# Background matmul steps of a recurrence dealt out by a table of rounds, three more columns beside it, and two banks from the last column on

### Which function is being tuned?

```python
def second_block(x, ...):
    hn = rms_norm(x, norm_mix[l])
    proj = jnp.einsum('bsd,dn->bsn', hn, w_in[l])
    p_rwkv, p_pool, p_att, p_gate = jnp.split(proj, split_at, axis=-1)
    p_rwkv = centred_token_shift(p_rwkv, ...)
    y_a, _ = rwkv7_bidir(p_rwkv, hn, ...)      # the recurrence
    y_b = multiscale_pool(p_pool, ...)
    y_c = gqa_axial(p_att, ...)
    gates = jax.nn.sigmoid(p_gate).reshape(B, S, N_BRANCH, D)
    merged = (gates[:, :, 0] * (y_a @ w_branch_rwkv[l]) + gates[:, :, 1] * (y_b @ w_branch_pool[l])
              + gates[:, :, 2] * (y_c @ w_branch_attn[l]))
    x = x + merged @ w_out[l]
    return rms_norm(x + expert_choice_ffn(rms_norm(x, norm_ffn[l]), ...), norm_final)

def rwkv7_bidir(p, ...):
    ...
    def step(state, inp):                      # once per token, in both directions
        r_t, w_t, k_t, v_t, kk_t, a_t = inp
        sa = jnp.einsum('dbhij,dbhj->dbhi', state, -kk_t)
        state = (state * w_t[..., None, :] + sa[..., :, None] * (kk_t * a_t)[..., None, :]
                 + v_t[..., :, None] * k_t[..., None, :])
        return state, jnp.einsum('dbhij,dbhj->dbhi', state, r_t)
    ...
```

### Which lines change?

The number of steps at each place is read from tables: one row of 24 rounds for each pair, and lists for the head, the places ahead of the products, and the tail. Three more gate columns stand beside the recurrence (21, that is 168 steps), of which the tables place 167. From column 17 on the columns alternate between banks 6 and 7; column 17 waits for the copy of the last pair's flips out of bank 6. One transposition behind the recurrence writes bank 5 in the place of bank 6. Two gate buffers change places, and the attention rounds hold 7 and 6 steps in the place of 8 and 8.

```diff
-FIRST, LAST = 3, 2
-AHEAD_OF_PRODUCTS, START, EVERY = 4, 4, 2
+FIRST_FILLS, START = (4, 4, 4, 4), 4
+AHEAD_FILLS = (0, 4, 8, 8)
+ROUND_FILLS = (
+    (0, 1, 0, 1, 0, 1, 0, 1, 0, 1, 0, 1, 0, 3, 3, 1, 0, 2, 0, 1, 0, 4, 0, 0),
+    (0, 3, 2, 1, 0, 1, 0, 1, 0, 1, 1, 1, 0, 5, 0, 2, 0, 1, 0, 1, 0, 4, 0, 0),
+    (0, 4, 2, 1, 0, 1, 0, 1, 0, 1, 1, 1, 0, 5, 0, 2, 1, 2, 0, 1, 1, 4, 0, 0),
+    (0, 1) * 12,
+)
+TAIL_AHEAD, TAIL_FILLS = 3, (3, 3) + (2,) * 11
-AT_NORM, AT_SCORES, AT_KEYS = 20, 8, 8
+AT_NORM, AT_SCORES, AT_KEYS = 20, 7, 6
-N_BESIDE = 10 + N_EARLY + 2
+N_BESIDE = 10 + N_EARLY + 5
+TWO_BANKS = 16
 ...
 def fill_bank(i):
-    return 6 if i > N_BESIDE and i % 2 else 7
+    return 6 if i >= TWO_BANKS and i % 2 else 7
 ...
 class Beside:
     def __call__(self):
-        if self.round % EVERY == EVERY - 1:
-            self.fill(1)
+        self.fill(self.fills[self.round])
         steps(self.gen, share(self.round, ROUNDS, self.n))
 ...
-        for j in range(24 - N_EARLY):
+        for j in (0, 1, 2, 4, 5, 3, *range(6, 24 - N_EARLY)):
             self.gates.append(area[:, keep + j * T:keep + (j + 1) * T])
 ...
 def tensor_program(e, m, s, feed):
 ...
-            elif i <= N_BESIDE:
+            elif i <= TWO_BANKS:
                 e.wait_ge(s.fill_out, i)
             else:
                 e.wait_ge(s.fill_out, i - 1)
-                e.wait_ge(s.qk_a, QK_A["v"])
+                e.wait_ge(s.bc_tok, KR)
 ...
     def invert(ct, un, between):
-        if ct:
-            fill(AHEAD_OF_PRODUCTS)
+        fill(AHEAD_FILLS[ct])
 ...
-    for _ in first:
-        fill(FIRST)
+    for i, _ in enumerate(first):
+        fill(FIRST_FILLS[i])
 ...
-    for _ in tail:
-        fill(LAST)
+    fill(TAIL_AHEAD)
+    for i, _ in enumerate(tail):
+        fill(TAIL_FILLS[i])
     fill(fill.left)
     fill.left = (34 - N_BESIDE) * KD + 2 * KD * KR
 ...
-        ins = flip(B[6][:, j * P:(j + 1) * P], m.att[:, 5, j * P:(j + 1) * P])
+        ins = flip(B[5][:, j * P:(j + 1) * P], m.att[:, 5, j * P:(j + 1) * P])
 ...
 def scalar_program(e, m, s, dram):
 ...
-                if 10 + N_EARLY <= i < N_BESIDE:
+                if i - 10 - N_EARLY in (0, 1, 2):
                     e.wait_ge(s.rwkv_out, i - 9 - N_EARLY)
```

More of the change, by code:

```diff
@@ L316, in __init__ @@
     def __init__(self, fill, ct, tail, ahead):
-        self.fill, self.gen, self.round = fill, itertools.chain(tail, ahead), 0
+        self.fill, self.gen, self.fills, self.round = fill, itertools.chain(tail, ahead), ROUND_FILLS[ct], 0
         self.n = FINISH_STEPS * (ct > 0) + PREPARE_STEPS * (ct + 1 < KR)
     def __call__(self):
-        if self.round % EVERY == EVERY - 1:
-            self.fill(1)
+        self.fill(self.fills[self.round])
         steps(self.gen, share(self.round, ROUNDS, self.n))
@@ L1996, in scalar_program @@
     e.wait_ge(s.qk_pe, QK_PE["v"] + 1)
-    act(m.vtok, B[6][:, 0:T], ACT.Copy).then_inc(s.qk_a, 1)
+    act(m.vtok, B[5][:, 0:T], ACT.Copy).then_inc(s.qk_a, 1)
     e.wait_ge(s.qk_v, QK_V["var"] + 3)
```

### Where does the old version spend its time?

The page is one execution under the profiler, slowest core; times in us unless marked ns, Lnnn a source line. Parts: engine busy times, 40 slices in busy tenths (PEclk is TensorE's granted clock), DMA queues, the critical chain, the costliest instruction groups (busy, mean ns, idle before and its releaser), DMA issues.

```text
span 1579.0 us, 29179 instructions
## 1 busy us (share of the span) xinstructions
PE 1395.1 (88%) x12700; PEld 1095.7 (69%) x12700; DVE 801.3 (51%) x1745; ACT 288.9 (18%) x704; POOL 71.1 (5%) x97
## 2 busy tenths in 40 slices
PE   8999999999999999999898999999986666666664
PEld 7778999997789999987666778888752232233222
DVE  6896999887659987466665533243210000000001
ACT  2452000002320010013433432221200000000001
POOL 0240000000000000011101103000000000000000
PEclk9999999999999999999999999999997797788778
DMA  9984568769627644442000013339899999999997
GB/s 396 382 322 160 221 240 319 294 233 421 252 81 270 254 163 163 162 156 108 29 29 29 29 50 111 134 107 385 332 418 420 420 420 419 420 420 419 419 419 294
DMA packets 58080, 407.55 MB, mean 258 GB/s; under 512 B 6232, under 2 KB 8536, under 8 KB 9312
## 3 DMA queue, kind: packets, MB, share of 16 engines
q1 hardware_dynamic: 52976, 383.01, 60.8%
q10 hardware_dynamic: 4976, 22.66, 3.6%
HBM read 404.59 MB, written 1.06 MB: 257 GB/s over the span
## 4 chain that ended last, share of the span: by engine, by line
PE 58%; DMA 24%; DVE 12%; ACT 2%; SPq 2%; issue 1%; POOL 1%; POOLq 0%; ACTq 0%; DVEq 0%
PE bank L670 57%; DMA arena<-weights 14%; DMA weight_ring<-weights 9%; DVE arena L2111 3%; DVE arena L2117 2%; DMA residual_T<-weights 2%; ACT arena L1654 2%; SPq L3051 1%; DVE arena L2139 1%; DVE weight_ring L2139 1%; PE bank L677 1%; DVE arena L2291 1%; DVE normed_T L2117 1%; POOL arena L2955 1%; DVE arena L2114 1%
## 5 line engine op out<-in xcount | busy, mean ns | idle before, releaser
L670 PE MATMUL bank<-arena 64*64 64x64 f32 (+6 forms) x6534 | 539.4, 302 | 74.0 <-DMA arena<-weights 50.5
L670 PEld LDWEIGHTS bank<-arena 64*64 64x64 f32 (+4 forms) x6534 | 418.4, 157 | 180.7 <-DMA arena<-weights 64.4
L670 PE MATMUL bank<-normed_T,weight_ring 128*128 128x256 f32 (+1 forms) x1680 | 355.3, 351 | 3.6 <-ACT arena L1654 2.4
L670 PEld LDWEIGHTS bank<-normed_T,weight_ring 128*128 128x128 f32 x1680 | 281.2, 191 | 39.8 <-ACT arena L1654 5.0
L670 PE MATMUL bank<-arena,weight_ring 128*128 128x256 f32 (+2 forms) x1468 | 285.4, 336 | 1.7 <-DVE arena L2117 1.6
L1654 ACT ACTIVATE arena<-bank 128x256 f32<-128x256 f32 (+3 forms) x320 | 115.4, 367 | 900.2 <-PE bank L670 549.5
L670 PEld LDWEIGHTS bank<-arena,weight_ring 128*128 128x128 f32 x1468 | 240.3, 191 | 27.7 <-issue 4.6
L2117 DVE SCALAR_TENSOR_TENSOR ies_modulation_rows_rstd<-ies_modulation_rows_rstd,bank 128x256 f32<-128x256 f32 x32 | 13.5, 421 | 275.7 <-ACT ies_modulation_rows_rstd L1654 150.1
L670 PE MATMUL bank<-normed_T,arena 128*128 128x128 f32 (+2 forms) x626 | 116.1, 335 | 6.9 <-DMA normed_T<-weights 4.8
L2111 DVE TENSOR_TENSOR arena<-bank,arena 128x256 f32<-128x256 f32 (+2 forms) x225 | 89.1, 418 | 54.1 <-PE bank L670 41.0
L670 PEld LDWEIGHTS bank<-normed_T,arena 128*128 128x128 f32 (+1 forms) x626 | 91.7, 185 | 16.3 <-DMA normed_T<-weights 5.1
(11 more groups left out here) (165 smaller groups left out, 756.1 us busy)
## 6 DMA issues: line engine op xcount, KB each, us to landing
weight_ring<-weights SPq DMA_DIRECT2D x198, 1024.0 KB, 7.0
arena<-weights SPq DMA_DIRECT2D x151, 1024.0 KB, 26.8
arena<-weights ACTq DMA_DIRECT2D x14, 1024.0 KB, 19.0
normed_T<-weights SPq DMA_DIRECT2D x7, 1024.0 KB, 27.7
residual_T<-weights SPq DMA_DIRECT2D x7, 1024.0 KB, 27.9
arena<-packed ACTq DMA_DIRECT2D x1, 2785.5 KB
arena<-bias_by_distance ACTq DMA_DIRECT2D x2, 1024.0 KB, 10.8
arena<-x SPq DMA_DIRECT2D x1, 1024.0 KB, 4.9
```

Of the source, the lines that this page charges most:

```text
L670: return e.matmul(out, lhsT, rhs, start=start, stop=stop, skip_group_check=True)
```

### How long did it take before?

| | |
|---|---|
| median of 3 runs | 1577.63 us |
| profiled execution, its own time | 1580.84 us |
| its span | 1579.0 us |
| TensorE (PE) busy | 1395.1 us, 88% |
| VectorE (DVE) busy | 801.3 us, 51% |
| ScalarE (ACT) busy | 288.9 us, 18% |
| DMA | 407.55 MB, mean 258 GB/s |

### Did it help?

Faster: a run takes 1.2% less time than it did.

The changed kernel takes 1559.05 us in the median of 4 runs (1558.05 to 1560.74), the kernel before beside it 1579.06 us: a ratio of 0.9875, with a 95% interval of 0.9862 to 0.9888, that is some 18 to 22 us saved.

The account below looks back on a forecast made before the run. TensorE was taken as the recurrence's fullest engine, losing time to in-order waits and clock falls. Hidden waits of 10 us, 4 us of clock and 1.5 us of copy waits made about 15.5 us saved: 1562 us, range 1552 to 1573.

Parts of the forecast that it names:

- 53 steps move into the recurrence: Recurrence: 30 steps come from the run behind it, 24 from attention, one is left; about 0.45 us each.
- the steps return only in part in the recurrence: Recurrence: only what doesn't fit TensorE's waits returns; 10 of 17 us of waits taken as hidden.
- The clock: Recurrence: three falls after waits, about 3 us each; two of them go in part, saving 4 us.
- The second bank: Run behind the recurrence: alternating banks removes waits for ScalarE's copy, saving 1.5 us.
- an earlier end of attention moves the end one for one: Experts' loads at 420 GB/s are issued behind attention, so its earlier end moves the kernel's end nearly one for one.
- 24 us leave the stretch behind: Full stretch behind the recurrence: TensorE has hardly an idle microsecond there, so moving steps out saves about 24 us.
- the way to a slower kernel: Bursts ahead of small matmuls VectorE needs: 24 us return, waits stay, attention gives back half; about 1588 us; slower had 0.07.

Follow-up runs that it names:

- the other six kernels: The kernel before (1579.06 us); old deal (1580.27), plus round-13 bursts (1579.03), plus four-step shift (1572.07); changed kernel shifted one step (1571.73), without round-13 bursts (1572.79).
- Without the burst about round 13: Against the changed kernel, 13 steps in rounds 13 and 14 of pair 0 and round 13 of pairs 1 and 2 go behind the recurrence; 1572.79 us.

### Why was the prediction right, and where it was thin?

The forecast was a sum: no work disappears, 53 steps move into the recurrence, and what is saved is 10 us of its waits, 4 us of the clock's falls and 1.5 us of waits for ScalarE's copy. That made 15.5 us and 1562 us; measured were 20.0 us and 1559.05 us.

**The main cause.** The changed kernel does 44 more background steps between the start of the first head pair's rounds and that of the fourth's, 19 us of work at 0.43 us a step, in 1.9 us less than before. They stand in TensorE's waits, and no column of 8 steps ends inside one of their bursts. From the rounds of pair 0 to the end of the run behind the recurrence, waits fell from 18.6 to 4.0 us, and the time that the clock's falls took from 10.3 to 0. With the steps dealt as before and everything else of the change the kernel took 1580.27 us, with the new table 1559.05. In the two of these pairs that show no fall of the clock under either deal, 28 more steps, 12.0 us of work, took 3.1 us more, and waits fell by 9.7 us: so the steps do hide in the waits with no help from the clock.

**That the steps return only in part in the recurrence** was right, and better than forecast. The forecast took 10 us of 17 as hidden and held against it that a burst of 5 steps is longer than the longest wait (2.3 us against 1.8) and that short waits get whole steps. Those 17 us, the waits for VectorE between 670 and 940 us, shrank to 1.1; with the waits for ScalarE, which grew from 0.9 to 2.1, 14.7 us of 18.1 went. The steps ahead of the products and the bursts of 3 and 4 stand where shorter waits were. Where the steps stand counts: as many of them dealt evenly over the rounds gave 1571.66 us.

**The clock** was forecast at 4 us, two of three falls in part. All three are gone, and they took 10.3 us of granted clock. Two pairs that had the same steps with and without a fall differ by 1.2 and 2.9 us, so by an estimate from these three were worth some 4 to 9 us in time. That they went because the waits were filled isn't shown by an experiment of its own. What the profiles show is that the changed kernel has no wait over 0.8 us in the recurrence and no fall, that the even deal has waits up to 1.5 us and no fall, and that the other six kernels have waits of 1.7 us or more and one to three falls each, though not behind each such wait. How much of the gain is the clock's was not isolated by a run.

**The second bank** was forecast at 1.5 us, by the waits for ScalarE's copy in the run behind the recurrence. They are gone (1.9 us there before), but so is that run: one of its 30 steps is left. With the steps dealt as before, two banks and 54 steps in that run, the copy cost 0.47 us at each of the three columns' ends there that still had one bank, and nothing in the 40 steps behind them. So the alternation does save such waits; that kernel, with the thinner attention, was no faster even so (1580.27 us, beside 1578.46 of the kernel before). Whether the new table needs the second bank no run shows.

**That an earlier end of attention moves the end one for one** was right: the attention branch's long run of matmuls begins 21.06 us earlier and the span is 21.0 shorter.

**That 24 us leave the stretch behind** was a little too much: the attention lost 24 steps, 10.4 us, but got only 7.7 us shorter. 1.6 us of the rest are new waits for VectorE, which the fuller rounds before did not have; 1.1 us is not explained. This give-back stood in the forecast only as part of the way to a slower kernel. The 1588 us there don't follow from its own terms: with 24 us back in the recurrence, 13.6 us out of the run (30 steps) and half of the attention's 10.9 us, the sum is about 1583.

**The step that was missing** is where columns end. The forecast compared the places of the bursts with the places of the waits, and nothing else. That the number fits is luck in this, since the table that it was made for lets no column end inside a burst there. With the same places and one step fewer in the head the columns end one step later, the waits for ScalarE's copy rise from 2.1 to 12.6 us, and the kernel takes 1571.73 us, so some 60% of the gain is lost. A burst that a column's end cuts waits for ScalarE's copy, and in ScalarE's order that copy stands behind another that itself waits 3.88 us for VectorE, whose delay the burst was to cover. And bursts of 5 and 6 steps at the longest waits alone, with all else dealt as before, gave nothing (1579.03 us) as long as columns ended inside them, and 7.0 us (1572.07) once four more steps in the head had shifted the columns' ends behind them; 3.3 us of that is the waiting of the two cut bursts of 5. For a table with the columns one step off the forecast's sum would have been the same, about 1562 us, and some 10 us too low.

The Trainium skill (Perfetto Trace Analysis, "Matmuls") asks that independent matmul groups rotate through different banks of PSUM, so that the copy out of one passes under the next. The runs agree in the small, with 0.47 us at a column's end from one bank. What they add is that one bank is nearly enough where other work between two columns covers the copy: the changed kernel has its first 17 columns in one bank and 2.1 us of waits for the copy between 670 and 940 us.

### What carries over to other kernels?

Work dealt into an in-order engine's waits costs little only as long as it depends on nothing that the wait is for; here 12.0 us of it took 3.1 us. Look at each burst's own buffer: where it changes bank, who empties it, and what that engine has ahead of it in its order. Then count steps, not only places, since a step added anywhere shifts the ends of all later groups; and when a part of such a table is tested alone, keep the count.

### What did the runs show of the hardware that was not expected?

Falls of the clock differ between executions with the same waits: three in the profile before, one in the kernel with the steps dealt as before at the same places. Nor does a fall stand behind the longest wait alone. Two of the three before came behind waits of 1.77 and 1.78 us; that of pair 0 began at 761 us, behind two shorter waits close together:

```profile
758.15 0.68 PE L670 MATMUL bank<-arena 64*64 64x64 f32 x16 [0.81 <-DVE arena L2111]
760.04 0.68 PE L670 MATMUL bank<-arena 64*64 64x64 f32 x16 [1.21 <-DVE arena L2111]
```

Without the burst about round 13 the clock fell at the same place, behind 0.92 and 1.20 us. In each fall the granted clock stood at 0.50, the lower of the two levels that the Trainium skill (TensorE: Matmul & The Clock Gate, "What's actually happening") gives, 1.2 of 2.4 GHz. And a fall cost less than the clock it took, 1.2 and 2.9 us of 3.4 in the two pairs that can be compared; in pair 2, where it cost 1.2, the waits were 1.6 us shorter with it.
